# The parameter stage of a decoder step: transposes ahead of the modulation rows, rotation angles doubled in turns, modulation rows in column groups, eight weight buffers, far tables in the next stage

**Trace summary.** The page is one execution under the profiler, slowest core; times in us unless marked ns, Lnnn a source line. Parts: engine busy times, 40 slices in busy tenths (PEclk is TensorE's granted clock), DMA queues, the critical chain, the costliest instruction groups (busy, mean ns, idle before and its releaser), DMA issues. The chain is left out here.

```text
span 1857.6 us, 26445 instructions; the slowest of 8 cores (1838.0 to 1857.6 us)
## 1 busy us (share of the span) xinstructions
PE 1658.4 (89%) x11323; PEld 1526.4 (82%) x11323; DVE 724.8 (39%) x1360; ACT 413.7 (22%) x643; POOL 495.7 (27%) x340
## 2 busy tenths in 40 slices
PE   5747777779999799999999999999989999777997
PEld 1524555569999699999999999999979999556997
DVE  7568777732113652222322222222284111372202
ACT  1013233332113521212121212121252000151100
POOL 3351311111332442323232323232541110330000
PEclk9668898889999788899999999999999999798998
DMA  9349878842110111111111111111111131337980
GB/s 239 91 112 277 262 233 240 252 142 61 46 46 23 46 46 46 46 46 46 47 46 46 46 46 47 46 46 58 46 35 32 25 106 58 100 109 204 296 293 13
DMA packets 141143, 187.75 MB, mean 101 GB/s; under 512 B 7233, under 2 KB 97729, under 8 KB 141028
## 3 DMA queue, kind: packets, MB, share of 16 engines
q1 hardware_dynamic: 122148, 170.99, 31.0%
q10 hardware_dynamic: 16496, 7.87, 1.7%
q0 software_dynamic: 2384, 7.21, 1.4%
HBM read 171.72 MB, written 1.72 MB: 93 GB/s over the span
## 5 line engine op out<-in xcount | busy, mean ns | idle before, releaser
L1061 PE MATMUL ps<-hhi,first_whi 128*128 128x344 f32 x1344 | 440.2, 328 | 10.6 <-DVE first_wlo L1046 8.3
L1062 PE MATMUL ps<-hhi,first_wlo 128*128 128x344 f32 x1344 | 435.8, 324 | 0.0
L1063 PE MATMUL ps<-hlo,first_whi 128*128 128x344 f32 x1344 | 435.7, 324 | 0.0
L1061 PEld LDWEIGHTS ps<-hhi,first_whi 128*128 128x128 f32 x1344 | 259.7, 193 | 13.2 <-DVE first_wlo L1046 8.6
L1062 PEld LDWEIGHTS ps<-hhi,first_wlo 128*128 128x128 f32 x1344 | 259.2, 193 | 1.2 <-issue 0.7
L1063 PEld LDWEIGHTS ps<-hlo,first_whi 128*128 128x128 f32 x1344 | 259.3, 193 | 0.0
L1061 PE MATMUL ps<-kk,first_whi 128*128 128x344 f32 x768 | 251.2, 327 | 0.5 <-POOL first_wlo L1046 0.5
L1063 PE MATMUL ps<-kk,first_whi 128*128 128x344 f32 x768 | 249.8, 325 | 0.0
L1062 PE MATMUL ps<-kk,first_wlo 128*128 128x344 f32 x768 | 248.9, 324 | 0.0
L1046 POOL TENSOR_TENSOR first_wlo<-first_wraw,first_whi 128x2048 fp32r<-128x2048 f32 x26 | 119.9, 4611 | 253.7 <-ACT first_whi L1040 253.7
L1524 DVE SCALAR_TENSOR_TENSOR pair<-ps,pair 128x344 f32<-128x344 f32 x96 | 49.6, 517 | 299.7 <-ACT pair L1431 298.3
(11 more groups left out here) (462 smaller groups left out, 2300.7 us busy)
## 6 DMA issues: line engine op xcount, KB each, us to landing
ring<-w_ada_in SPq DMA_DIRECT2D x45, 1024.0 KB, 8.7
e_raw<-mlp_w_in SPq DMA_DIRECT2D x32, 1024.0 KB, 18.8
wraw<-mlp_w_in SPq DMA_DIRECT2D x16, 1024.0 KB, 6.0
first_wraw<-mlp_w_in SPq DMA_DIRECT2D x16, 1024.0 KB
r_rot<-both SPq DMA_DIRECT2D x32, 256.0 KB, 3.8
ring<-w_ada_kv_in SPq DMA_DIRECT2D x8, 1024.0 KB, 9.1
first_wraw<-w_kv_in SPq DMA_DIRECT2D x6, 1024.0 KB
r_tz<-r_low ACTq DMA_DIRECT2D x64, 64.0 KB, 6.6
```

The costliest lines, as they stand in the source:

```text
L1061: pe.matmul(out, lhs[0], rhs[0], start=first, stop=False)
L1062: pe.matmul(out, lhs[1], rhs[0], start=False, stop=False)
L1063: return pe.matmul(out, lhs[0], rhs[1], start=False, stop=last)
```

**Old kernel.**

| what | before |
|---|---|
| time, median of 3 runs | 1853.53 us (1851.85 to 1853.66) |
| span of the profiled execution, slowest core | 1857.6 us |
| spans of the cores | 1838.0 to 1857.6 us |
| PE, DVE, ACT, POOL busy | 89%, 39%, 22%, 27% |
| PE busy in 80 to 100 us, 100 to 120 us | 8.35 us, 1.12 us |
| POOL busy in 80 to 100 us, 100 to 120 us | 19.40 us, 10.84 us |
| bytes moved by DMA | 187.75 MB |

**Reference program.**

```python
# modulation: sc = silu(c) for 1 prompt row and, on each core, 1 sample row
mod = (sc @ w_ada[layer] + b_ada[layer])           # 1024 -> 6 * 1024
h = x * (1.0 + scale_m) + shift_m                  # scale and shift: parts of mod

# parameters of the mixer, 64 groups x 64 states
dt = exp(log_dt)[:, None]
mag = exp(lr * dt)
ar, ai = mag * cos(li * dt), mag * sin(li * dt)
er = ((ar - 1) * lr + ai * li) / (lr * lr + li * li)
ei = (ai * lr - (ar - 1) * li) / (lr * lr + li * li)
bbr, bbi = er * br - ei * bi, er * bi + ei * br
# recurrence over 1024 steps: s[t] = a * s[t-1] + bb u[t];  y = Re(c s) + d u
```

**Patch.** It does the following.

- `w_ada` has eight buffers (`EARLY = 8`), so that all eight parts are issued without a wait. A row's eight products of 128 rows of weights go to four column groups of TensorE (`j = k % 4`), each with its own 32 partitions of PSUM; the four partial rows are kept, and are added when the row is turned, by multiplying with `fold` in place of the identity.
- Rotations: before, each was the square of the last, with a step of Newton's method. After, the angle is taken in turns, multiplied by 8, 16, ..., 512, reduced, and all seven go through one sine and one cosine.
- Copies of `b`, `c` and the state with real and imaginary parts swapped are no longer loaded, but made by ScalarE from the turned ones.
- TensorE turns `b`, `c`, the state and the parameter rows between the modulation rows; ScalarE takes out `b`, `c`, the state and the distances.
- Modulation and sample inputs are spread to groups in one pass of `select`.
- GpSimd makes the near tables in `params_block`, and the far tables and `turn_tables(0)` in `ssm_block`, where the first copy to `r_rot` follows the loads of the first half tile in SyncE's program.

```diff
-EARLY = 6
+EARLY = 8
...
-            for s in range(2 * NSL):
-                if s >= EARLY:
-                    sp.wait_ge(row_done, s - EARLY + 1)
+            for s in range(SLOTS):
                 sp.dma_start(slot(s), first[:, :, s * WC:(s + 1) * WC]).then_inc(ada_in[s], 16)
...
             for n in range(ADAS):
-                sp.wait_ge(row_done, max(s for s in range(2 * NSL) if s % EARLY == n) + 1)
+                sp.wait_ge(row_done, n + 1)
                 sp.dma_start(m.ring[:, n].rearrange("p (k n) -> p k n", n=512), ada_part(a, n)).then_inc(m.ring_in[n], 16)
...
+            pool.wait_ge(unit_ready, 1)
+            pool.tensor_copy(rows[:, ROTC:ROTC + NROT, hi], rc).then_inc(turns_spread, 1)
+            pool.tensor_scalar(rows[:, ROTS:ROTS + NROT, hi], rs, -1.0, None, ALU.mult).then_inc(turns_spread, 1)
...
-            product(m.far_c[:, :, 4:8], m.far_s[:, :, 4:8], few[:, 0, 2], few[:, 1, 2], last(NROT - 1), last(2 * NROT - 1))
...
-            ch(turn_tables(pool, ch, m, 0))
+            near_tables(pool, ch, m)
...
+            ch(ts(t(6), t(0), 1.0 / (2 * math.pi), None, ALU.mult))
+            for k in range(NROT):
+                q = ts(turns[:, k, :], t(6), float(L << k), None, ALU.mult)
+            ch(q)
+            ch(ts(whole[:], turns[:], MAG, None, ALU.add))
+            ch(ts(whole[:], whole[:], MAG, None, ALU.subtract))
+            ch(tt(turns[:], turns[:], whole[:], ALU.subtract))
...
-            unit(t(3), t(1))
-            xr, xi = t(3), t(1)
-            for k in range(3 + NROT - 1):
-                o = (t(3), t(1)) if k < 2 else (rc[:, k - 2, :], rs[:, k - 2, :])
-                cmul(o[0], o[1], xr, xi, xr, xi, 1)
-                unit(*o)
-                xr, xi = o
...
+            def row(s):
+
+                pe.wait_ge(ada_in[s], 16)
+                if s >= 2:
+                    pe.wait_ge(rows_out, s - 1)
+                for k in range(KT):
+                    j = k % 4
+                    first = SCT0 + k * GROUP
+                    q = pe.matmul(m.ps[j * GROUP:(j + 1) * GROUP, s % 2, 0:WC], m.sct[:, first:first + GROUP], slot(s)[:, k, :],
+                                  start=(k < 4), stop=(k >= 4))
+                q.then_inc(row_done, 1)
+
+            def turn_row(s):
+
+                pe.wait_ge(rows_out, s + 1)
+                for i in range(2):
+                    t = 2 * s + i
+                    q = pe.matmul(m.ps[:, 7, t * NC2:(t + 1) * NC2], m.arows[:, s // NSL, (t % KT) * P:(t % KT + 1) * P],
+                                  m.fold[:, 0:NC2], start=True, stop=True)
+                q.then_inc(mod_turned, 1)
...
-            for s in range(2 * NSL):
-                pe.wait_ge(ada_in[s], 16)
-                if s >= 4:
-                    pe.wait_ge(rows_out, s - 3)
-                for k in range(KT):
-                    q = pe.matmul(m.ps[0:NC2, s % 4, 0:WC], m.sct[:, SCT0 + k * GROUP:SCT0 + k * GROUP + NC2], slot(s)[:, k, :], start=(k == 0), stop=(k == KT - 1))
-                q.then_inc(row_done, 1)
...
+            row(6)
+            turn_row(5)
+            pe.wait_ge(ends_ready, 1)
+            pe.wait_ge(turns_spread, 2)
+            pe.wait_ge(powers_spread, 2)
+            pe.wait_ge(given_out, 15)
+            for k, j in enumerate((2, 3, 4, 0, 1)):
+                if k >= 3:
+                    pe.wait_ge(turned_out, k - 2)
+                for n in range(8 * j, min(8 * j + 8, NPT)):
+                    q = pe.transpose(m.ps[:, 2 + k % 3, (n % 8) * G:(n % 8 + 1) * G], rows[:, n, :], idg)
+                q.then_inc(turned, 1)
+            row(7)
+            turn_row(6)
+            turn_row(7)
+            pe.wait_ge(mixed_ready, 1)
             for g in range(GB):
-                q = pe.matmul(m.ps[:, 6, g * 16:(g + 1) * 16], m.select[:, g * P:(g + 1) * P],
-                              m.modt[:, 0:16, 0], start=True, stop=True)
+                q = pe.matmul(m.ps[:, 6, g * MIX:(g + 1) * MIX], m.select[:, g * P:(g + 1) * P], mixed[:], start=True, stop=True)
             q.then_inc(spread_turned, 1)
...
             def spread_tables(n):
 
                 b, src = n % 2, slice(n % 2 * NP, (n % 2 + 1) * NP)
+                sp.wait_ge(rot_ready, n // 2 + 1)
                 if n >= 2:
-                    sp.wait_ge(rot_ready, n // 2)
                     sp.wait_ge(pq_ready, n - 1)
...
-            spread_tables(0)
-            spread_tables(1)
             for n in range(HALVES):
                 for k in range(PER):
                     if ADAS + PER * n + k < ADA_SLOTS:
                         load_ada(ADAS + PER * n + k)
+                if n == 0:
+                    spread_tables(0)
+                    spread_tables(1)
                 if n + 2 < HALVES:
                     spread_tables(n + 2)
...
-            for i in range(1, KT):
-                for b in range(2):
-                    pool.wait_ge(rot_in[b], 32 * i)
+            far_tables(pool, ch, m)
+            for i in range(KT):
+                if i >= 1:
+                    for b in range(2):
+                        pool.wait_ge(rot_in[b], 32 * i)
                 turn_tables(pool, ch, m, i).then_inc(rot_ready, 1)
-                pool.wait_ge(rot_ready, i)
+                pool.wait_ge(rot_ready, i + 1)
```

More of the change, by code:

```diff
@@ L143, in params_block @@
         tmpi = sb("ptmpi", [G, NP], I32)
[L144 to L145 removed]
         rows = sb("prows", [G, NPT, P])
[L147 to L149 removed]
+        lo, hi = slice(0, NP), slice(NP, P)
+        ar, ai = rows[:, 0:NPOW, lo], rows[:, IMP:IMP + NPOW, hi]
+        rc, rs = rows[:, ROTC:ROTC + NROT, lo], rows[:, ROTS:ROTS + NROT, lo]
+        turns, whole, square = (sb(n, [G, NROT, NP]) for n in ("pturns", "pwhole", "psquare"))
+        brow = sb("brow", [G, P, GC])
+        crow = sb("crow", [P, KT, P])
+        hrow = sb("hrow", [G, P])
         bst0, bsw0 = sb("bst0", [P, GC, G]), sb("bsw0", [P, GC, G])
         mix = sb("bmix", [P, G, GC])
[L153 to L155 removed]
+        mixed, signs = sb("pmixed", [P, MIX]), sb("psigns", [P, 1])
         cond = sb("cond", [NC2, D])
@@ L164, in params_block @@
         rows_out = S("p_rows_out")
-        ada_in = [S(f"p_ada_in{n}") for n in range(2 * NSL)]
+        ada_in = [S(f"p_ada_in{n}") for n in range(SLOTS)]
         small_in, skip_in, tables_in, dist_out = S("p_small_in"), S("p_skip_in"), S("p_tables_in"), S("p_dist_out")
-        params_ready, angle_ready, trig_done = S("p_rows_ready"), S("p_angle"), S("p_trig")
+        rows_ready, ends_ready, powers_ready, unit_ready = S("p_rows_ready"), S("p_ends"), S("p_powers"), S("p_unit")
+        powers_spread, turns_spread = S("p_powers_spread"), S("p_turns_spread")
@@ L176, in params_block @@
+        xs_turned = S("p_xs_turned")
         tables = [
-            (m.select[:], a["c_select"]),
-            (m.comb[:], a["c_comb"]), (m.valid[:], a["c_valid"].rearrange("o c -> (o c)").partition_broadcast(P)), (onehot[:], a["c_bucket"]), (relx[0:32, :], a["rel_bias"]),
+            (onehot[:], a["c_bucket"]), (relx[0:32, :], a["rel_bias"]),
+            (brow[:, 0:NP, :], a["ssm_b_re"][0]), (brow[:, NP:P, :], a["ssm_b_im"][0]),
+        ]
+        for k, name in enumerate(("ssm_c_re", "ssm_c_im")):
+            tables.append((crow[:, :, k * NP:(k + 1) * NP], a[name][0].rearrange("(t g) h p -> (g h) t p", g=GB)))
@@ L179, in params_block @@
+        for k, name in enumerate(("state_ssm_re", "state_ssm_im")):
+            tables.append((hrow[:, k * NP:(k + 1) * NP], a[name][0, 0]))
+        tables += [
             (brows1[0:96, :], a["b_ada"].rearrange("l (r f) -> (l r) f", f=P)),
@@ L235, in _ @@
                 pool.dma_start(out, src).then_inc(tables_in, 16)
+            with nc.allow_non_contiguous_dma(reason="1024 single values, once"):
+                pool.dma_start(m.dskip[:], a["ssm_d"].rearrange("l (g h) -> (l h) g", h=GC)).then_inc(skip_in, 16)
             pool.wait_ge(cond_in, 48)
@@ L280, in _ @@
[L280 to L286, removed]
@@ L311, in _ @@
-            act.wait_ge(b_out, 2)
-            act.wait_ge(mod_turned, 1)
-            for t in range(2 * KT):
-                act.activation(m.modt[:, t, :], m.ps[:, 7, t * NC2:(t + 1) * NC2], ACT.Identity,
-                               bias=m.bat[:, t:t + 1]).then_inc(mod_added, 1)
+                act.copy(m.arows[:, s // NSL, (s % NSL) * WC:(s % NSL + 1) * WC], m.ps[:, s % 2, 0:WC]).then_inc(rows_out, 1)
+            re, im = slice(0, NP), slice(NP, P)
+            keep_row(0)
+            act.wait_ge(angle_ready, 2)
@@ new lines, in _ @@
+            act.activation(rs, turns[:], ACT.Sin).then_inc(trig_done, 1)
+            act.activation(rc, whole[:], ACT.Sin).then_inc(trig_done, 1)
+            keep_row(1)
+            act.wait_ge(powers_ready, 1)
+            act.copy(rows[:, 0:NPOW, hi], ar).then_inc(powers_spread, 1)
+            act.mul(rows[:, IMP:IMP + NPOW, lo], ai, -1.0).then_inc(powers_spread, 1)
+            keep_row(2)
+            keep_row(3)
```

(167 more changed lines are left out.)

165 lines of the change are left out of this document (57 added, 108 removed).

**Estimate beforehand.** The prediction took the parameter stage, ending with GpSimd's chain behind TensorE's rows, to bound the part changed: 1853.5 - 48 (second stage begins earlier) + 10 (stall on late tables) = 1815 us, range 1803 to 1830.

**Outcome.** Change in run time: -1.1%.

The kernel after takes 1832.62 us (median of 4 runs, 1830.64 to 1833.79), against 1853.6 us (1851.85 to 1858.0) before in the same series: a ratio of 0.9888, 95% interval 0.9875 to 0.9900. That is 21 us less, where 39 were forecast. Runs in which one die ran at a lower clock are left out of every time and ratio here.

What follows compares the result with a forecast made beforehand.

Steps and rivals of the forecast that it cites:

- the parameter stage 48 us shorter: First stage: GpSimd's near tables finish near 62 us, so the second stage begins near 66, 48 us earlier.
- 10 given back: Second stage's start: late tables stall VectorE about 10 us, giving 1853.5 - 48 + 10 = 1815 us.
- The rival of the prediction: Second stage: transfers bound it, late tables push every slot back, all 48 us repaid, 1858 us; chance of slower 0.02.
- a row takes about 1 us and the rows follow the weights: TensorE's modulation rows: about 1 us each instead of 3.5, following the weights, whose last part lands near 45 us.
- GpSimd makes the near tables in 14.2 us: End of the parameter stage: GpSimd begins near 48 us, needs 14.2 us and finishes near 62.
- the stall is about 10 us: Second stage: table copy lands near 92 us behind three weight loads, against VectorE's need at 82: about 10 us.
- later slots may absorb it partly: Second stage after the stall: later slots may make up part of the about 10 us.
- the 17.9 us of the forecast: GpSimd's far tables and first rotation tables, 17.9 us, moved into the second stage, ending near 84 us.

**Why the prediction was off.**

**The direction was right, the size was not.** Forecast: 1815 us, the parameter stage 48 us shorter, 10 given back. Measured: 1832.62 us, the stage 40.1 us shorter in the median of the cores, 22.6 given back by the end of the state-space stage, which leaves 17.5 at the start of the stage behind it; the median of the cores' whole times fell by 19.7 us and the time of the slowest core by 21. Below, "use n" is VectorE's n-th first product with the rotation tables, one in each of the 16 half tiles of the second (state-space) stage, and times of uses and starts are medians over the cores of one profiled run.

**The main cause of the measured outcome.** The kernel is faster because the whole parameter stage, in front of everything, ends 40.1 us sooner. It is faster by only 21 us because the first rotation tables reach the second stage late. Their copy is bound twice: GpSimd makes far and first rotation tables until about 17 us after the stage's start, and in SyncE's program the copy stands behind three 1 MB weight loads that wait for TensorE and end just then. Either bond alone keeps most of the delay: with the far and first rotation tables left out, the kernel took 1833.4 us and use 1 still came 27.2 us after the stage's start; with the copy ahead of the loads and the tables kept, it came after 23.8 us instead of 28.7 (ratio to before 0.9863 instead of 0.9888). With both removed, use 1 came after 14.6 us without a wait, and use 16, the last, 258.3 us after the stage's start, instead of 278.5; before the change it was 257.3. The kernel then took 1819.36 us (ratio 0.9836). What was given back is therefore this wait and what follows from it. The rival of the prediction, that the transfers bound the second stage and all 48 us are repaid, is not borne out.

**Step "a row takes about 1 us and the rows follow the weights": half right.** On the slowest core a row took 1.93 us up to the last, and TensorE had hardly a pause from 37 to 60 us, so the last row ran at 55.99 us instead of near 45. On five of the eight cores the time fell to 1.07 us from 46 or 47 us on. GpSimd's start was forecast at 48 us and came at 50.9 in the median, 55.09 on the slowest core. With 46 products that are not needed put into its early waits, TensorE took 1.07 us for the second to fourth row on all cores, but for the last rows on two cores only, and nothing was gained (start of the second stage 76.0 us, time 1833.16 us). This step is about 3 us of the miss.

**Step "GpSimd makes the near tables in 14.2 us": the term that was mis-sized in the first stage.** It took 20.7 us in the median, 6.5 more. Before, its first four large products ran while VectorE copied out of PSUM, at 1.09 us each; after, they run beside VectorE's six products that make `bst` and `bsw`, and take 2.07 to 2.69 us, while VectorE's third takes 2.68 instead of 1.98. The forecast itself had the overlap, as it let both end near 62 us, but priced GpSimd's work as if it were alone. Two rows of before, the first beside a copy out of PSUM, the second beside VectorE's products:

```profile
83.99 1.09 POOL L259 TENSOR_TENSOR hot_c<-pfew 128x512 f32<-128x512 f32 x1
...
94.20 1.94 POOL L260 TENSOR_TENSOR far_s<-pfew,prot 128x128 f32<-128x128 f32 x1
```

The Trainium skill, page "SBUF — State Buffer", section "Who interferes with whom", says that a VectorE operation with both inputs in SBUF contends with GpSimd's reads; the trace agrees. With the far tables put back behind the near ones, GpSimd made this far product of 128x128 in 0.40 us, once VectorE was done, where before, beside VectorE, it took 1.94.

**Step "the stall is about 10 us": right as to where, short by 2 to 3 us.** Use 1 came 28.7 us after the stage's start instead of 16.3, so 12.4 us late. The copy was forecast to land some 8 us after the tables, by its wait behind three loads; on the slowest core it took 11.1 from issue to use, and 6.1 on that core when the loads stood behind it. The Trainium skill, page "DMA: Bandwidth & Descriptors", section "Queues, rings and completion order", has descriptors of one queue consumed in ring order on each DMA engine; the two times agree with that.

**Step "later slots may absorb it partly", so that 10 us are given back: the step that failed.** They added to it, and 22.6 us were given back. Use 2 came 16.7 us after use 1 instead of 11.8, use 3 20.8 after use 2 instead of 17.8. GpSimd's next rotation tables start when the copy has landed. Before, this was 10 us ahead of the first use, and they ran beside the making of weights; now it is at the first use, beside the scan, where four scans take 4.76 us instead of 1.37, and two neighbours 1.43 and 1.58 instead of 0.69: together the 5 us. Holding GpSimd back until the half tile was done brought the scans back to 1.37 us, but the kernel to 1836.72 us: GpSimd's products then slowed VectorE's next ones (1.76 instead of 1.02 us), and the copy of the tables left so late that the weight loads behind it in SyncE's program kept TensorE waiting, and VectorE behind it, some 13 us ahead of use 3. The longest such wait of TensorE is 3.4 to 4.5 us with the change, against 0.6 to 2.6 before; that it makes up the 3 us at use 3 fits, but no run takes it away alone. In the stall the DMA engines ran dry (99 GB/s from 100 to 120 us); from the third use to the last the stage ran at its old pace (212.9 us by the medians, against 211.2), and caught nothing up.

**The far tables' move did not pay.** Put back in the parameter stage, with all the rest of the change kept, they make that stage end 12.7 us later, not the 17.9 us of the forecast, and the kernel takes 1827.41 us (ratio 0.9861, interval 0.9841 to 0.9881), no slower than with the move and by the medians 5 us faster. So the gain comes from the rest of the change: rows in column groups, angles, transposes ahead of the rows, one pass for modulation and sample inputs, eight buffers. No run separates these.

**What to carry to other kernels.**

Work that is moved from one stage's end into the next stage's start saves nothing if the next stage's first consumer needs it soon: compare the slack there (16.3 us from the stage's start to the first use) with the time of the work moved in its new company (12.4 us with VectorE idle, 17.1 us beside it), and look at the place of its transfer in the issuing engine's program, since a copy behind loads that wait for buffers inherits their wait. Where two things hold the same transfer, an experiment that frees one can show little or nothing (here 4.9 us and 1.5 us of a delay of 12.4); free both before calling the rest a bound. And a duration taken from a trace holds for its neighbours: when a reordering sets VectorE and GpSimd side by side, price both anew from rows where they overlap.

**What the runs showed of the hardware.**

- Four scans of 128x128 on VectorE took 1.37 us alone and 4.76 us beside GpSimd's products of 128x512, a factor of 3.5. Products of 128x512 from SBUF suffered less: 1.76 instead of 1.02 us.
- A row of 16 products, four side by side in TensorE's column groups (256 columns each), took 1.93 us at first; on core 0 the row at 47 us took 1.07. On the slowest core all rows took 1.93 us, and the records show a granted clock of 1.00 from 20 to 60 us; on core 0 they show 0.82 from 46 to 62 us, where rows took 1.07. And 35 transposes took 3.99 us at a granted clock of 1.00 here, and the same 3.99 us at 0.50 before the change. So equal durations stood beside different clocks: in this stage the recorded clock did not tell at which of its levels, 1.2 or 2.4 GHz, the engine worked, and durations of equal rows were the better sign. After 40 extra products in a wait of 10 us the next rows took 1.07 us on all cores; on core 4 the one at 36.59 us took 1.94 again.
- Far and first rotation tables, the same work of GpSimd, took 12.4 us when VectorE was idle for almost all of it, and 17.1 us beside VectorE's work in the second stage.
